# A smaller load of constants: the small table on ScalarE's queue, identity and masked distances made by GpSimd

## The chip, the cores and the metric

The kernel runs on all 8 cores of one Trainium2 chip. Each core works on its own rows and exchanges nothing with the others. A core has five engines with instruction streams of their own: TensorE (PE, matrix products; its weight loads are PEld), VectorE (DVE), ScalarE (ACT), GpSimd (POOL) and SyncE (SP), which here does nothing but issue transfers. Sixteen DMA engines per core move data between the chip's memory (HBM) and the on-chip memory (SBUF). The metric is the device time of one execution in microseconds, that of the slowest core. "Before" is 269.76 us, the median of three runs.

## The reference, cut to what matters

One layer of a decoder: a prompt of 1024 tokens and eight samples of 4 new tokens, all in fp32.

```python
def block(x, c, ...):
    mod = (silu(c) @ w_ada + b_ada)                       # 6 kinds of shift, scale, gate
    h = rms_norm(x, g1) * (1 + sc1) + sh1
    u, q, k, v, ga, gb = split(h @ w_in)
    a = pool_mix(u, prefix, pos, w_pool, pool_scale)      # trailing means over 2, 4, 8, 16 tokens
    o = attention(q, k, v, sinks)                         # window of 128 keys
    merged = sigmoid(ga) * (a @ w_a) + sigmoid(gb) * (o @ w_b)
    x = x + gt1 * (merged @ w_out)
    h2 = rms_norm(x, g2) * (1 + sc2) + sh2
    return x + gt2 * (relu(h2 @ w_up) ** 2 @ w_down)      # then a final rms_norm

def attend(q, k, v, dist, valid, sinks):
    s = einsum(q, k) * scale - slopes * dist              # ALiBi: a penalty by distance
    s = where(valid, s, -1e30)                            # valid: 0 <= dist < 128 and pos_k >= 0
    m = maximum(max(s), sink)
    p = exp(s - m)
    return (p / (sum(p) + exp(sink - m))) @ v
```

## The kernel before

Core i takes prompt tokens 128 i to 128 i + 127 (`OWN`), the 128 tokens before them as a halo for keys and values (`HALO`), and sample i with its 4 tokens. Features lie on the 128 partitions, tokens along the free axis, so nearly every weight of the layer passes through every core once.

**The weights are one stream.** They are cut on the host into 77 blocks of 1 MB (`BLOCKS`, 128 partitions x 2048 floats), in the order in which they are used. SyncE issues them one after another into `ring`, which has 14 places (`RING`). From the fifteenth block on it first waits until the block that held the place has been used up (`block_used`). TensorE waits for each block by its place's semaphore (`landed(i)`). Some blocks of `w_ada` are multiplied by VectorE instead (`sweep`, `sweep_half`).

**Ahead of the stream** SyncE issues `small` (230 floats per partition) and `xT` in two halves. `small` holds the conditioning `c`, biases, norm gains, sinks, the flag `halo` (0 on core 0, which has no tokens before its own, and 1 on the others) and, in its last 128 columns, the 128x128 identity `ident`, which TensorE uses to transpose. Behind the block `("gate", 1)`, the nineteenth of the stream, SyncE issues `table` (1280 floats per partition): its first 256 columns are `dist`, the distance from each own token to each key of the halo and of its own, with 1e33 (`MASKED`) where the key is not seen; behind them lie the sample's bias, pooling state, cached keys and values, and `w_pool`.

**At the start** ScalarE waits for `small` (`small_in`), takes the sigmoid of `c` (`c_sig`) and then squares the first half of `xT`. VectorE makes `c_pad` from `c_sig`, folds the squares, and TensorE sums them over the partitions with `ones`. GpSimd sets constants (`ones`, `choose`, `c_pad` to zero) and signals `const_done`, for which VectorE, TensorE and ScalarE wait once each. Then it waits for `table` and does the pooling.

**Where the constants are used:** `ident` at each transposition (first in `pair_turn(0)`), `dist` in VectorE's scores, `stt(probs[:, h, :], of_table("dist"), -slope, psum...)` at L768, and `halo` in `pooling_inputs`.

The stages in their order: modulation and input projection (`pair_rows`, `first`), gates, scores and softmax, pooling, the branches `a` and `b`, `out`, `up_first` and `up`, `down` (L630, 16 blocks), and the last normalisation, after which SyncE sends `y`.

Of the kernel before, what the change touches and what calls it, by code (L numbers as in the profile page):

```python
# [14 lines left out]
ALU = mybir.AluOpType  # L15
# [143 lines left out]
def decoder_step(nc, a, out):  # L159
    ctx = ExitStack()  # L160
    with ctx:  # L161
        def sb(name, shape):
            return ctx.enter_context(nc.sbuf_tensor(name, shape, F32))
# [51 lines left out]
        probs_s = sb("probs_s", [P, 2, 2 * SAMPLE_ROWS])  # L215
        spare = sb("spare", [P, 1])
        psum = ctx.enter_context(nc.psum_tensor("psum", [P, 8, 512], F32))
# [18 lines left out]
        small_in, table_in = sem("small_in"), sem("table_in")  # L236
        const_done, c_sig_done, c_done = sem("const_done"), sem("c_sig_done"), sem("c_done")
        sq_act, sq_folded, ss1_done, root1_done = sem("sq_act"), sem("sq_folded"), sem("ss1_done"), sem("root1_done")
# [48 lines left out]
        def _(sp):  # L287
            sp.dma_start(small[:, :], a["small"]).then_inc(small_in, 16)
            for half in range(2):
                ks = slice(half * DK // 2, (half + 1) * DK // 2)  # L290
                sp.dma_start(xT[:, ks, :], a["x"][:, ks, :]).then_inc(x_in[half], 16)  # L291
            for i in range(len(BLOCKS)):
                if i >= RING:

                    name, count = block_used(i - RING)
                    sp.wait_ge(signal[name], count)
                sp.dma_start(ring[:, i % RING, :], a["weights"][i]).then_inc(slot_in[i % RING], 16)  # L297
                if i == BLOCK_AT["gate", 1]:
                    sp.dma_start(table[:, :], a["table"]).then_inc(table_in, 16)

# [339 lines left out]
        def _(dve):  # L640
# [122 lines left out]

            dve.wait_ge(table_in, 16)
            for h in (0, 1, 4, 5, 2, 3, 6, 7):
                slope = 2.0 ** (-8.0 * (h + 1) / NH)
                dve.wait_ge(scores_done, NH // 2 + NH // 2 * (h % G // 2))
                stt(probs[:, h, :], of_table("dist"), -slope, psum[:, 4 + h // 2, (h % 2) * 2 * P:(h % 2 + 1) * 2 * P], ALU.mult, ALU.add).then_inc(scored, 1)  # L768
# [138 lines left out]
        def _(act):  # L907
            fn = nc.scalar.activation

            act.wait_ge(small_in, 16)  # L910
            fn(c_sig[:, :, :], of_small("c").rearrange("p (k r) -> p k r", r=2), ACT.Sigmoid).then_inc(c_sig_done, 1)
# [143 lines left out]
        def _(pool):  # L1055
# [6 lines left out]
            for r in range(2):  # L1062
                nc.gpsimd.memset(choose[:, r, r:r + 1], 1.0)
            nc.gpsimd.memset(c_pad[:, :, :], 0.0).then_inc(const_done, 1)

# [167 lines left out]
```

## Time and profile before

| | us |
|---|---|
| median of three runs | 269.76 (268.77 to 270.81) |
| the profiled execution, its own time | 267.63 |
| its span, first to last instruction, slowest core (core 1) | 265.8 |
| spans of the eight cores | 264.1 to 265.8 |
| TensorE busy | 231.5 (87% of the span) |
| VectorE, ScalarE, GpSimd busy | 119.2, 45.1, 22.0 |
| moved by DMA | 83.80 MB, mean 315 GB/s |

The profile is one execution; its own time is 1.8 us above its span and 2.1 us below the median of the runs. Busy shares are means over stages. Which engine sets the pace is read from what the others wait for, stage by stage.

### The profile page before, as it was taken

To read this page: it belongs to the slowest core of one execution; us is meant where nothing else is said; L and a number is where in the kernel's file an instruction comes from. 1 tells how busy PE (TensorE), PEld (TensorE's weight loads), DVE (VectorE), ACT (ScalarE), POOL (GpSimd) and SP (SyncE) were. 2 spreads that over 40 slices of the span, in tenths; PEclk is the share of its full clock that TensorE was granted. 3 is DMA by queue.
4 is the path that set the end of the run, shared out by engine and by line. 5 is a ranking of instruction groups with operands and counts; after the bars stand their busy time and mean duration, and the time that the engine had idled before them with its cause. 6 is when DMAs were issued, how large, how long until landed. Compare 5 with 4: busy or idle time off the path is not lost.

```text
span 265.8 us, 5333 instructions; the slowest of 8 cores (264.1 to 265.8 us)
## 1 busy us (share of the span) xinstructions
PE 231.5 (87%) x2315; PEld 218.6 (82%) x2315; DVE 119.2 (45%) x255; ACT 45.1 (17%) x124; POOL 22.0 (8%) x47
## 2 busy tenths in 40 slices
PE   0277988799997999999879997799999999999890
PEld 0156878699987979899779996799999999999790
DVE  0557372713499597896542036233115015060043
ACT  2320101042238213011200010133110000000051
POOL 1000000000290001913000000000000000000040
PEclk9999999999999999999999999999999999999998
DMA  6999999999999999999999999999999999999602
GB/s 136 329 325 348 338 340 343 346 341 338 331 344 353 329 325 343 329 344 338 341 345 341 332 348 311 337 332 353 338 332 345 343 345 345 340 333 341 202 5 81
DMA packets 13072, 83.80 MB, mean 315 GB/s; under 512 B 1912, under 2 KB 2680, under 8 KB 3192
## 3 DMA queue, kind: packets, MB, share of 16 engines
q1 hardware_dynamic: 13048, 83.46, 93.3%
q8 instruction: 18, 0.29, 0.4%
q14 instruction: 6, 0.05, 0.0%
HBM read 82.58 MB, written 0.87 MB: 314 GB/s over the span
## 4 chain that ended last, share of the span: by engine, by line
DMA 51%; PE 30%; SPq 16%; DVE 1%; issue 1%; ACT 0%; DVEq 0%
DMA ring<-in_weights 51%; SPq L297 15%; PE psum L394 12%; PE psum L538 6%; PE psum L600 6%; PE psum L630 3%; PE psum L512 1%; PE psum L499 1%; PE psum L342 1%; DVE inv L900 0%; PE psum L406 0%; SPq L291 0%; DVE x L904 0%; PE psum L569 0%; DVEq L161 0%
## 5 line engine op out<-in xcount | busy, mean ns | idle before, releaser
L630 PE MATMUL psum<-wide,ring 128*128 128x132 f32 x512 | 58.2, 276 | 0.7 <-DMA ring<-in_weights 0.7
L630 PEld LDWEIGHTS psum<-wide,ring 128*128 128x128 f32 x512 | 57.8, 190 | 1.2 <-DMA ring<-in_weights 1.2
L600 PE MATMUL psum<-pair,ring 128*128 128x132 f32 x384 | 45.1, 278 | 5.6 <-DMA ring<-in_weights 5.5
L600 PEld LDWEIGHTS psum<-pair,ring 128*128 128x128 f32 x384 | 43.8, 190 | 6.6 <-DMA ring<-in_weights 6.5
L696 DVE SCALAR_TENSOR_TENSOR early<-ring,c_pad,early 128x512 f32<-128x512 f32 (+1 forms) x36 | 31.1, 910 | 23.3 <-DMA ring<-in_weights 23.3
L435 PE MATMUL psum<-early,ring 128*128 128x132 f32 (+2 forms) x256 | 35.4, 296 | 5.2 <-DMA ring<-in_weights 4.0
L435 PEld LDWEIGHTS psum<-early,ring 128*128 128x128 f32 x256 | 32.9, 190 | 7.6 <-DMA ring<-in_weights 6.0
L394 PE MATMUL psum<-early,ring 128*128 128x132 f32 x160 | 19.4, 279 | 1.6 <-DMA ring<-in_weights 1.6
L394 PEld LDWEIGHTS psum<-early,ring 128*128 128x128 f32 x160 | 18.4, 190 | 2.5 <-DMA ring<-in_weights 1.9
L696 DVE SCALAR_TENSOR_TENSOR pair<-ring,c_pad,pair 128x1024 f32<-128x1024 f32 x14 | 17.8, 1275 | 0.0
L721 DVE TENSOR_TENSOR mod<-psum,small 128x8 f32<-128x8 f32 x8 | 1.3, 166 | 34.0 <-PE psum L376 19.9
L394 PE MATMUL psum<-mT,ring 128*128 128x132 f32 x128 | 14.9, 277 | 0.0
L394 PEld LDWEIGHTS psum<-mT,ring 128*128 128x128 f32 x128 | 14.6, 190 | 0.2 <-issue 0.2
L394 PE MATMUL psum<-pair,ring 128*128 128x132 f32 x128 | 14.6, 276 | 0.0
L394 PEld LDWEIGHTS psum<-pair,ring 128*128 128x128 f32 x128 | 14.5, 190 | 0.0
L451 PE MATMUL psum<-pair,ones 128*128 128x260 f32 x4 | 2.4, 714 | 11.8 <-DVE pair L659 11.8
L710 DVE SCALAR_TENSOR_TENSOR pair<-ring,c_pad,pair 128x512 f32<-128x512 f32 x18 | 12.2, 744 | 0.0
L1093 POOL TENSOR_TENSOR acc<-pair 128x132 f32<-128x132 f32 x2 | 1.0, 514 | 131.5 <-ACT pair L1050 128.1
L451 PEld LDWEIGHTS psum<-pair,ones 128*128 128x128 f32 x4 | 1.0, 310 | 12.5 <-issue 10.7
L406 PE MATMUL psum<-ring,c_pad 128*32 128x128 f32 x224 | 9.0, 317 | 2.4 <-DMA ring<-in_weights 2.4
L947 ACT ACTIVATE ada_row<-psum 128x256 f32<-128x256 f32 x2 | 0.8, 385 | 58.7 <-PE psum L342 58.7
L406 PEld LDWEIGHTS psum<-ring,c_pad 128*32 128x32 f32 x224 | 7.0, 127 | 4.3 <-issue 3.6
(168 smaller groups left out, 205.1 us busy)
## 6 DMA issues: line engine op xcount, KB each, us to landing
ring<-in_weights SPq DMA_DIRECT2D x77, 1024.0 KB, 33.6
xT<-in_x SPq DMA_DIRECT2D x2, 520.0 KB, 7.5
table<-in_table SPq DMA_DIRECT2D x1, 640.0 KB, 32.7
out_y<-x SPq DMA_DIRECT2D x1, 330.0 KB, 2.3
out_y<-x SPq DMA_DIRECT2D x1, 198.0 KB, 2.3
small<-in_small SPq DMA_DIRECT2D x1, 115.0 KB, 2.3
out_u<-ub SPq DMA_DIRECT2D x1, 68.0 KB
out_k<-kT SPq DMA_DIRECT2D x1, 64.0 KB
```

Of the source, the lines that this page charges most:

```text
L297: sp.dma_start(ring[:, i % RING, :], a["weights"][i]).then_inc(slot_in[i % RING], 16)
L342: last = mm(psum[32 * q:32 * q + 32, 3, 0:n], choose[:, r, :], product[:, r, q * n:(q + 1) * n], start=r == 0 and kind != "gate2", stop=r ...
L394: last = mm(to[:, 0:n], w[:, k, :], x[:, k, cols], start=k == 0, stop=k == DK - 1)
L406: last = mm(psum[32 * col:32 * col + 32, 3, 0:P], c_pad[:, k, :], w[:, kk, col, :], start=kk == 0 and (h == 0 or q in HALF_SWEPT), stop=k ...
L435: last = mm(psum[:, bank, cols], w[:, j, kk, :], hT[:, k, FROM[name[0]]:NX], start=k == 0 and cols.start == 0, stop=k == DK - 1, skip_grou ...
L451: last = mm(psum[:, 0, 0:NX], ones[:, :], x_sq[:, half * DK // 2, :], start=half == 0, stop=half == 1)
L499: last = nc.tensor.transpose(psum[:, 4 + 2 * kv + b, g * P:(g + 1) * P], probs[:, kv * G + g, b * P:(b + 1) * P], ident)
L538: last = mm(to[:, 0:NQ], w[:, k, :], x[:, k, :], start=k == 0, stop=k == NG - 1)
L600: last = mm(psum[:, bank, cols], w[:, j, kk, :], h2[:, k, :], start=k == 0 and cols.start == 0, stop=k == DK - 1, skip_group_check=True)
L630: last = mm(psum[:, bank, at:at + NQ], w[:, k, :], hid[:, f, :], start=f == 0, stop=f == FK - 1)
L696: product = stt(to[:, r, :], w, c_pad[:, k, r:r + 1], to[:, r, :], ALU.mult, ALU.add)
L710: product = stt(half_product[:, r, :], w[:, k, :], c_pad[:, k, r:r + 1], half_product[:, r, :], ALU.mult, ALU.add)
```

## The change

Two transfers become smaller and one of them changes its queue. SyncE no longer issues `small`. ScalarE issues its first 102 columns as its first instruction; the identity columns are not loaded. Of `table` the columns behind `dist` are loaded. GpSimd makes the identity from `ones` with one affine select ahead of `const_done`, and then `dist` with an iota, two affine selects and, for the halo's columns, a maximum with 1e33 where the flag `halo` is 0. VectorE waits for the new semaphore `dist_done` ahead of the scores.

```diff
-        spare = sb("spare", [P, 1])
+        spare, no_halo = sb("spare", [P, 1]), sb("no_halo", [P, 1])
...
         @block.sync
         def _(sp):
-            sp.dma_start(small[:, :], a["small"]).then_inc(small_in, 16)
             for half in range(2):
...
                 if i == BLOCK_AT["gate", 1]:
-                    sp.dma_start(table[:, :], a["table"]).then_inc(table_in, 16)
+                    loaded = slice(TABLE["dist"].stop, TABLE["all"])
+                    sp.dma_start(table[:, loaded], a["table"][:, loaded]).then_inc(table_in, 16)
...
             dve.wait_ge(table_in, 16)
+            dve.wait_ge(dist_done, 1)
             for h in (0, 1, 4, 5, 2, 3, 6, 7):
...
         @block.scalar
         def _(act):
             fn = nc.scalar.activation
 
+            loaded = slice(0, SMALL["ident"].start)
+            act.dma_start(small[:, loaded], a["small"][:, loaded]).then_inc(small_in, 16)
             act.wait_ge(small_in, 16)
...
         @block.gpsimd
-            nc.gpsimd.memset(c_pad[:, :, :], 0.0).then_inc(const_done, 1)
+            chain.step(nc.gpsimd.memset(c_pad[:, :, :], 0.0))
+            nc.gpsimd.affine_select(ident, ones[:, :], [[-1, P]], ALU.is_equal, 0.0, base=0, channel_multiplier=1).then_inc(const_done, 1)
+
+
+            dist, behind = of_table("dist"), [[-1, HALO + OWN]]
+            chain.step(nc.gpsimd.iota(dist, behind, base=HALO, channel_multiplier=1, allow_small_or_imprecise_dtypes=True))
+            chain.step(nc.gpsimd.affine_select(dist, dist, behind, ALU.is_ge, MASKED, base=HALO, channel_multiplier=1))
+            chain.step(nc.gpsimd.affine_select(dist, dist, [[1, HALO + OWN]], ALU.is_ge, MASKED, base=WIN - 1 - HALO, channel_multiplier=-1))
+            pool.wait_ge(small_in, 16)
+            chain.step(nc.gpsimd.tensor_scalar(no_halo[:, :], of_small("halo"), -MASKED, MASKED, ALU.mult, ALU.add))
+            nc.gpsimd.tensor_scalar(dist[:, 0:HALO], dist[:, 0:HALO], no_halo[:, :], None, ALU.max).then_inc(dist_done, 1)
```

SyncE's queue up to the last weight block, as a difference of the two orders (sizes are partitions x floats):

```order
 L286 UNCONDITIONAL_BRANCH
-L288 DMA small<-in_small 128x230
-L291 DMA xT<-in_x 128x1040 x2
-L297 DMA ring<-in_weights 128x2048 x19
-L299 DMA table<-in_table 128x1280
-L297 DMA ring<-in_weights 128x2048 x58
+L290 DMA xT<-in_x 128x1040 x2
+L296 DMA ring<-in_weights 128x2048 x19
+L299 DMA table<-in_table 128x1024
+L296 DMA ring<-in_weights 128x2048 x58
```

The two halves of `xT` and all weight blocks move up by one place, and `table` is 256 floats per partition shorter.

ScalarE's first instructions before (`pair` is the buffer of the squares here, `spare` a throwaway):

```order
L911 ACT_TABLE_LOAD
L911 ACTIVATE c_sig<-small 128x16
L913 ACTIVATE pair<-xT 128x1040
L932 ACT_TABLE_LOAD
L932 ACTIVATE spare<-small 128x1
```

And with the change:

```order
L912 DMA small<-in_small 128x102
L914 ACT_TABLE_LOAD
L914 ACTIVATE c_sig<-small 128x16
L916 ACTIVATE pair<-xT 128x1040
L935 ACT_TABLE_LOAD
```

The issue of `small` now stands ahead of the table load; all behind it is in its old order.

GpSimd from its last constants to the first step of the pooling, before (an `ISA` row sets up the engine's code and computes nothing):

```order
L1063 MEMSET choose 128x1 x2
L1064 MEMSET c_pad 128x256
L1067 COPY ub<-table 128x4x15
L1075 ISA
L1075 TENSOR_TENSOR win_a<-ub 128x4x161
```

And with the change:

```order
L1066 MEMSET choose 128x1 x2
L1067 MEMSET c_pad 128x256
L1068 ISA
L1068 AFFINE_SELECT small<-ones 128x128
L1072 IOTA table 128x256
L1073 AFFINE_SELECT table<-table 128x256
L1074 AFFINE_SELECT table<-table 128x256
L1076 TENSOR_SCALAR no_halo<-small 128x1
L1077 TENSOR_SCALAR table<-table,no_halo 128x128
L1080 COPY ub<-table 128x4x15
L1088 TENSOR_TENSOR win_a<-ub 128x4x161
```

Six instructions stand between the constants and the pooling, `const_done` is signalled by the first of them, and the `ISA` row has moved from the pooling to the identity.

## Rows read from the trace of the kernel before

**Rows 1.** The page: the span, and the DMA engines' busy share in 40 slices.

```profile
span 265.8 us, 5333 instructions; the slowest of 8 cores (264.1 to 265.8 us)
...
DMA  6999999999999999999999999999999999999602
```

**Rows 2.** Stretches of core 1: busy us by engine, clock, DMA share, GB/s.

```profile
0.00:5.00 5.00, 0.00 (x0) 0.00 (x0) 0.17 (x1) 1.50 (x2) 0.95 (x11) 1.00 0.56 96
2.00:251.20 249.20, 223.10 (x2246) 210.55 (x2246) 113.44 (x235) 39.22 (x107) 18.27 (x30) 1.00 0.99 334
...
168.90:250.40 81.50, 81.50 (x738) 80.49 (x738) 21.86 (x35) 7.46 (x18) 0.00 (x0) 1.00 0.99 337
```

**Rows 3.** DMA issues by line: size of each, median us from issue to landing.

```profile
table<-in_table SPq DMA_DIRECT2D x1, 640.0 KB, 32.7
...
small<-in_small SPq DMA_DIRECT2D x1, 115.0 KB, 2.3
```

**Rows 4.** SyncE's queue in order of time: start us, us, what.

```profile
0.72 0.38 SPq L288 DMA_DIRECT2D small<-in_small  x1
1.16 0.89 SPq L291 DMA_DIRECT2D xT<-in_x  x2
2.09 36.12 SPq L297 DMA_DIRECT2D ring<-in_weights  x19
38.26 2.40 SPq L299 DMA_DIRECT2D table<-in_table  x1
```

**Rows 5.** TensorE of core 1 in order of time, 155 to 256 us.

```profile
168.87 1.62 PE L600 MATMUL psum<-pair,ring 128*128 128x132 f32 x12 [1.41 <-DMA ring<-in_weights]
...
249.38 1.08 PE L342 MATMUL psum<-early,choose 128*32 128x256 f32 x16
251.19 1.17 PE L630 MATMUL psum<-wide,ring 128*128 128x132 f32 x8 [0.73 <-DMA ring<-in_weights]
```

**Rows 6.** TensorE of core 0, its last wait for a weight block.

```profile
168.26 1.62 PE L600 MATMUL psum<-pair,ring 128*128 128x132 f32 x12 [1.48 <-DMA ring<-in_weights]
```

**Rows 7.** Core 1, TensorE's waits for weight blocks: us in total, times, longest.

```profile
PE psum L600 <- DMA ring<-in_weights: 5.5, 4, 1.9
PE psum L435 <- DMA ring<-in_weights: 4.0, 3, 1.7
PE psum L406 <- DMA ring<-in_weights: 2.4, 3, 1.1
PE psum L394 <- DMA ring<-in_weights: 1.6, 2, 0.8
```

**Rows 8.** All engines in order of time, the first 24 us.

```profile
0.72 1.28 ACT L911 ACT_TABLE_LOAD   x1 [0.72 <-PEq L1219]
...
1.23 0.31 POOL L1064 MEMSET c_pad<- 128x256 f32 x1
...
3.08 0.22 ACT L911 ACTIVATE c_sig<-small 128x16 f32<-128x16 f32 x1 [1.07 <-DMA small<-in_small]
3.40 0.17 DVE L654 TENSOR_TENSOR c_pad<-c_sig,small 128x16 f32<-128x16 f32 x1 [3.40 <-ACT c_sig L911]
8.29 1.07 ACT L913 ACTIVATE pair<-xT 128x1040 f32<-128x1040 f32 x1 [5.00 <-DMA xT<-in_x]
...
9.39 0.70 DVE L658 TENSOR_TENSOR pair<-pair 128x520 f32<-128x520 f32 x1 [5.82 <-ACT pair L913]
...
14.13 3.64 PE L406 MATMUL psum<-ring,c_pad 128*32 128x128 f32 x64
```

**Rows 9.** GpSimd's work by form: count, busy us, mean ns of one.

```profile
L1080 POOL TENSOR_SCALAR dT<-win_a 128x128 f32<-128x128 f32 x2 | 1.1, 530 | 0.1
...
L1075 POOL TENSOR_TENSOR win_b<-win_a 128x477 f32<-128x477 f32 x1 | 1.0, 979 | 0.1
```

**Rows 10.** GpSimd and VectorE around the arrival of the large table.

```profile
71.03 0.23 POOL L1067 COPY ub<-table 128x60 f32<-128x60 f32 x1 [69.49 <-DMA table<-in_table]
71.35 1.26 POOL L1075 TENSOR_TENSOR win_a<-ub 128x644 f32<-128x644 f32 x1
...
72.83 2.74 DVE L768 SCALAR_TENSOR_TENSOR wide<-table,psum 128x256 f32<-128x256 f32 x8 [3.35 <-PE psum L481]
```

More of the change, by code:

```diff
@@ L236, in decoder_step @@
         small_in, table_in = sem("small_in"), sem("table_in")
-        const_done, c_sig_done, c_done = sem("const_done"), sem("c_sig_done"), sem("c_done")
+        const_done, c_sig_done, c_done, dist_done = sem("const_done"), sem("c_sig_done"), sem("c_done"), sem("dist_done")
         sq_act, sq_folded, ss1_done, root1_done = sem("sq_act"), sem("sq_folded"), sem("ss1_done"), sem("root1_done")
```

## The prediction, made before the changed kernel ran

> **What bounds the kernel now.** I read the page first. The DMA engines are busy in nine tenths or more of every slice from the second to the 37th of 40 [rows 1]. A table of stretches makes this exact: from 2.0 to 251.2 us they are busy to 0.99 and bring 334 GB/s, while before 5 us they are busy to 0.56 only [rows 2]. So the weights are one transfer without a gap, and every byte ahead of a block delays it. The reader should then ask whether that delay reaches the end, because TensorE is busy too: between 168.9 and 250.4 us it is busy for 81.50 of 81.50 us [rows 2]. The list of TensorE's instructions answers this. At 168.87 us it had waited 1.41 us for a weight block, then it worked without a pause until 250.46, and at 251.19 it had waited 0.73 us for another block [rows 5]. Core 0 shows the same at its place: its last wait of this kind, 1.48 us, ends at 168.26 us, and the rest is TensorE's own work [rows 6]. Ahead of that TensorE waits for blocks in every stage: 4 + 3 + 3 + 2 waits, 13.5 us in all [rows 7]. The weight stream up to about 168 us therefore sets when the long run of TensorE starts, and the run has a fixed length. If all blocks land earlier by some amount, both the start of this run and the landing at 251.19 move by that amount, and so does the end.
>
> **What the change removes.** The table shrinks from 1280 to 1024 floats per partition and the small one from 230 to 102, so 128 x (256 + 128) x 4 B = 196,608 B less of 83.80 MB. Both lie ahead of the block that lands at 168.87 us; the table landed by 71 us [rows 10]. At 334 GB/s [rows 2] these bytes are worth 0.59 us. This is the main term, and it needs nothing but a full queue. The large table's part is 0.39 us of it, the small one's 0.20 us.
>
> The second term is the issue. SyncE spent from 0.72 to 1.16 us on `small`, and `xT` and all blocks stand behind it [rows 4]. They now start 0.44 us sooner. This counts in full only if the DMA engines had nothing to do in that time. But they were then moving `small` itself: its 115 KB at 334 GB/s fill 0.35 of the 0.44 us. On the other side the engines are idle for 2.2 of the first 5 us [rows 2], and some of that lies between the first packets and the full stream. The bounds are 0 and 0.44 us; I take 0.1, near the 0.44 - 0.35 = 0.09 us that the rows leave uncovered, and keep 0.44 for the range.
>
> **What it adds on ScalarE.** One transfer is issued ahead of the table load. SyncE needed 0.38 us for the same one [rows 4], so the table load of 1.28 us ends at 0.72 + 0.38 + 1.28 = 2.4 us. Behind it wait the sigmoid and then the squares of `xT`. The sigmoid started at 3.08 us, when `small` had landed 2.3 us after its issue [rows 3, 8], so the 0.38 us are hidden by that wait. If `small` lands later than before, because it now shares the engines with `xT`, the squares have cover until `xT` lands at about 7.9 us (8.29 less 0.44) [rows 8].
>
> The Trainium skill speaks against this edit in one point: "DMA: Bandwidth & Descriptors", section "Specifications", wants 512 B per piece for full rate and has a read-modify-write below it, and a row of the small table is now 408 B where it was 920 B. If by that page the 51 KB went at half the rate, which is my estimate, the sum would be 0.15 us smaller. No run so far shows a load with such rows.
>
> **What it adds on GpSimd.** `const_done` was signalled when the memset of `c_pad` ended, at 1.54 us [rows 8]. Now an affine select of 128x128 stands ahead of it. The trace has none. The nearest row from below is the 0.31 us of a 128x256 memset, from above the 0.98 us of a two-input operation over 128x477 [rows 8, 9]; I take the 0.53 us of a one-input operation over 128x128 [rows 9], which with a step between gives 2.2 us. VectorE's `c_pad` waited for the sigmoid until 3.40 us, its next work began at 9.39 us, and TensorE first reads `c_pad` at 14.13 us [rows 8]. So the signal may come up to 7 us later at no cost. Once that cover is gone, TensorE starts later, and its 13.5 us of waits for blocks [rows 7] take that up before the end moves.
>
> The four operations for `dist` (an iota, two selects of 128x256, a maximum of 128x128) and one on a single column follow. By the same rows each of the large ones lies between 0.31 and 0.98 us, so the five end by about 6 us, or a little after `small` has landed. VectorE uses `dist` at 72.83 us, after a wait for TensorE's scores [rows 10], so its new wait has a cover of more than 60 us. The `ISA` row moves to the identity. Ahead of the pooling it cost nothing visible: the copy ended at 71.26 us and the next operation began at 71.35 us [rows 10].
>
> For that row the Trainium skill, "GPSIMD Engine Reference", section "Instruction dispatch", has about 6 us on the first call of freshly loaded code. By this page `const_done` would come at about 8.2 us rather than 2.2 us, still ahead of VectorE's next work; the sum stays, but the cover shrinks from 7 us to 1 us, and the chance that the start is late grows. The 0.09 us in the trace of before speaks against it.
>
> **The sum.** 0.59 + 0.1 = 0.7 us sooner: span 265.8 to 265.1, the profiled execution 267.63 to 266.9. The three runs have their median 2.1 us above the profiled one, and I carry the difference over: 269.76 - 0.7 = 269.1 us. That is 0.26%; a measurement of this kernel tells about 1% from no change, and the three runs themselves span 2.0 us.
>
> **Rivals.**
>
> *First, the time is hidden anyway.* TensorE is the bound in 81.5 us of the span [rows 2], and a core whose last wait for a block was shorter than 0.7 us cannot gain all of it there. For: at 251.19 us the wait was only 0.73 us. Against: that wait stays as long as the one at 168.87 us moves by the same amount, and this one was 1.41 us [rows 5]. It would give 269.5 to 269.8 us.
>
> *Second, the whole 0.44 us of the issue count*, and the start is smoother, because `xT` no longer stands behind the small table. Then 0.59 + 0.44 = 1.03 us: 268.7 us. For: the DMA engines are far from full before 5 us [rows 2]. Against: the bytes of `small` still go through them.
>
> *Third, slower: the small table is late on its new queue.* SyncE's queue is full from 2 us on, and a transfer that has to wait its turn among the blocks takes 32.7 us from issue to landing, as the large table did [rows 3]. If the DMA engines served ScalarE's transfer behind SyncE's, `small` would land at 0.72 + 32.7 = 33.4 us. ScalarE runs in order, so the squares of `xT`, which ran at 8.29 us, would wait, and with them all of TensorE, for 25 us. Of that 13.5 us are taken up by the waits for blocks [rows 7]; the other 11.8 us reach the end: 269.1 + 11.8 = 280.9 us. It decides once `small` lands after 8.3 + 13.5 = 21.8 us. Against it: at 0.72 us nothing is queued ahead on either queue, and `small` needed 2.3 us.
>
> *Fourth, the change does not do what it says*: the changed order shows both shorter loads, so the bytes do go; only the issue may gain nothing, which is 0.59 us and inside the forecast.
>
> **How the numbers follow.** The forecast, with the fourth case, 0.66 (269.1 us, between 268.7 and 269.4 on the same runs). Hidden anyway 0.20. The whole issue gained, or more, 0.09; of this 0.05 beyond 1%, from something at the start that these rows do not show. Small table late, or the identity far beyond its cover, 0.05, all of it slower by over 1%. So faster by over 1% 0.05, within 1% 0.90, slower 0.05. The range takes the lowest run of before less the whole 1.03 us, 267.7, and the highest run less a little, 270.7; what lies outside is the late table and the unexplained gain, and runs that scatter more than these three.
>
> **What would show it.** In the profile of the changed kernel: 0.20 MB less moved; `xT` issued at about 0.72 us and the first block at about 1.65 us; `small` landed well ahead of `xT`; the sigmoid at 3 to 5 us; the affine select ended by 2 to 3 us and the last operation on `dist` by 8 us; VectorE's scores still released by TensorE; DMA share 0.99 until the last block; TensorE's last long run starting 0.7 us sooner than 168.87 us and as long as before. The prediction is wrong if the DMA engines show a gap, if TensorE's first matmul is later than 14.13 us by more than its later waits can take, or if the granted clock falls below the 1.00 of the stretch from 168.9 to 250.4 us [rows 2], which would lengthen a run that no load can shorten.

## The result and the profile after

The changed kernel took 267.32 us (median of 22 runs, 266.59 to 282.10), the kernel before 268.77 us (22 runs, 267.06 to 288.18). The ratio is 0.9949 with a 95% interval of 0.9927 to 0.9971: half a per cent faster, about 1.4 us. The profiled execution took 267.1 us, its span is 265.4 us on the slowest core, core 0, and 262.3 to 265.4 us on all eight. Executions in which some cores ran at a lower granted clock are in the medians and their ranges, but not in the ratios and means.

One core of one execution scatters by about 1 us, as much as the effect. The experiments below therefore also use the *mean core*: the mean of the eight spans of an execution, averaged over the runs, as its difference to the kernel before in the same batch, with its standard error. Each batch ran on another chip, with the kernel before beside it, whose mean core differs between them (265.29, 264.98, 265.29 and 265.14 us). The changed kernel's own mean core is 264.29 us in the runs above and 264.14 and 264.04 us below; 264.2 stands for it where a batch has none of its own.

The first lines of the page, which answer to [rows 1], and then a table of stretches of core 1, the core of [rows 2] (busy us of the engines, clock, DMA share, GB/s):

```profile
span 265.4 us, 5343 instructions; the slowest of 8 cores (262.3 to 265.4 us)
...
DMA  7999999999999999999999999999999999999502
...
DMA packets 13072, 83.60 MB, mean 315 GB/s; under 512 B 2040, under 2 KB 2680, under 8 KB 3192
```

```profile
0.00:5.00 5.00, 0.00 (x0) 0.00 (x0) 0.00 (x0) 1.28 (x1) 2.35 (x15) 1.00 0.49 113
2.00:251.20 249.20, 226.09 (x2260) 213.66 (x2261) 114.08 (x237) 39.75 (x107) 20.14 (x35) 0.99 0.99 333
168.20:250.40 82.20, 81.82 (x740) 80.63 (x740) 21.87 (x35) 7.87 (x19) 0.00 (x0) 1.00 0.98 334
```

The bytes are gone: 83.60 MB instead of 83.80. The stream has no gap, 0.99 as before. The first 5 us bring 113 GB/s instead of 96 on this core; the means of the eight cores are 137 and 129, so most of that difference is this core's own.

SyncE's queue, answering to [rows 4] (start, us, what):

```profile
0.80 0.86 SPq L290 DMA_DIRECT2D xT<-in_x  x2
1.70 35.44 SPq L296 DMA_DIRECT2D ring<-in_weights  x19
37.19 2.68 SPq L299 DMA_DIRECT2D table<-in_table  x1
```

Here the first block is issued at 1.70 us; it was 2.09. The sizes and the times to landing, answering to [rows 3] (KB, median us):

```profile
table<-in_table SPq DMA_DIRECT2D x1, 512.0 KB, 32.2
...
small<-in_small ACTq DMA_DIRECT2D x1, 51.0 KB, 4.9
```

All engines of core 0 in order of time, the first 12 us, answering to [rows 8] (start, us, what, and in brackets the wait and what ended it):

```profile
0.80 0.40 ACTq L912 DMA_DIRECT2D small<-in_small  x1
...
1.23 1.28 ACT L914 ACT_TABLE_LOAD   x1 [1.23 <-PEq L1232]
...
1.69 0.29 POOL L1068 TENSOR_SCALAR_AFFINE_SELECT small<-ones 128x128 f32<-128x128 f32 x1
...
1.95 0.34 POOL L1072 IOTA table<- 128x256 f32 x1
2.44 0.40 POOL L1073 TENSOR_SCALAR_AFFINE_SELECT table<-table 128x256 f32<-128x256 f32 x1
2.98 0.40 POOL L1074 TENSOR_SCALAR_AFFINE_SELECT table<-table 128x256 f32<-128x256 f32 x1
5.71 0.21 ACT L914 ACTIVATE c_sig<-small 128x16 f32<-128x16 f32 x1 [3.20 <-DMA small<-in_small]
5.83 1.05 ACT L916 ACTIVATE pair<-xT 128x1040 f32<-128x1040 f32 x1
...
6.13 0.61 POOL L1077 TENSOR_SCALAR table<-table,no_halo 128x128 f32<-128x128 f32 x1
...
11.97 1.93 PE L406 MATMUL psum<-ring,c_pad 128*32 128x128 f32 x32
```

The small table now lands 4.9 us after its issue instead of 2.3, and the squares follow the sigmoid without a wait for `xT`: the cover of the small table, which the prediction put at some 5 us, is used up. Still TensorE's first `c_pad` products come at 11.97 us. [rows 8] is core 1; core 0 before had them at 12.26 us:

```profile
12.26 1.93 PE L406 MATMUL psum<-ring,c_pad 128*32 128x128 f32 x32
```

So TensorE starts 0.3 us sooner on this core, and 0.4 us sooner in the mean of the eight (12.92 and 12.50 us). GpSimd has `dist` ready at 6.74 us.

TensorE's last waits for blocks, first core 0 and then core 1, answering to [rows 6] and [rows 5]:

```profile
167.79 1.62 PE L600 MATMUL psum<-pair,ring 128*128 128x132 f32 x12 [1.20 <-DMA ring<-in_weights]
...
196.92 43.36 PE L630 MATMUL psum<-wide,ring 128*128 128x132 f32 x384
241.43 7.47 PE L630 MATMUL psum<-wide,ring 128*128 128x132 f32 x64 [1.15 <-DMA ring<-in_weights]
```

```profile
167.25 1.62 PE L600 MATMUL psum<-pair,ring 128*128 128x132 f32 x12 [0.96 <-DMA ring<-in_weights]
...
171.72 11.07 PE L600 MATMUL psum<-pair,ring 128*128 128x132 f32 x96 [0.38 <-DMA ring<-in_weights]
...
197.02 50.56 PE L630 MATMUL psum<-wide,ring 128*128 128x132 f32 x448
```

Core 0 was 0.47 us sooner at 167.79 than in [rows 6] and then lost more to a wait at 241.43 that it did not have before; core 1 was 1.62 us sooner than in [rows 5]. The stream sets both, but by which block differs from core to core and from execution to execution, which is why one core proves little.

GpSimd and VectorE where the large table arrives, answering to [rows 10]:

```profile
69.48 0.23 POOL L1080 COPY ub<-table 128x60 f32<-128x60 f32 x1 [62.73 <-DMA table<-in_table]
69.80 1.26 POOL L1088 TENSOR_TENSOR win_a<-ub 128x644 f32<-128x644 f32 x1
...
71.41 2.74 DVE L769 SCALAR_TENSOR_TENSOR wide<-table,psum 128x256 f32<-128x256 f32 x8 [2.90 <-PE psum L481]
```

VectorE's scores are released by TensorE as before; the new wait for `dist` costs nothing.

### The profile page after: what moved, and what is told of

Read it like the earlier page. It is cut to its first block, busy times and chain, and to the rows that moved or that the text cites. A ratio compares the mean times of both kernels' runs of the same rounds, so it can differ in the third digit from the quotient of the medians.

```text
span 265.4 us, 5343 instructions; the slowest of 8 cores (262.3 to 265.4 us)
## 1 busy us (share of the span) xinstructions
PE 233.6 (88%) x2315; PEld 221.1 (83%) x2315; DVE 119.3 (45%) x255; ACT 45.0 (17%) x124; POOL 24.2 (9%) x53
## 2 busy tenths in 40 slices
DMA packets 13072, 83.60 MB, mean 315 GB/s; under 512 B 2040, under 2 KB 2680, under 8 KB 3192
## 4 chain that ended last, share of the span: by engine, by line
DMA 50%; PE 32%; SPq 14%; DVE 1%; issue 1%; ACT 0%; DVEq 0%
DMA ring<-in_weights 50%; SPq L296 14%; PE psum L394 11%; PE psum L630 6%; PE psum L600 6%; PE psum L538 4%; PE psum L435 3%; PE psum L342 1%; PE psum L512 1%; PE psum L406 0%; PE psum L353 0%; DVE inv L901 0%; DVE x L905 0%; SPq L290 0%; PE psum L569 0%
## 5 line engine op out<-in xcount | busy, mean ns | idle before, releaser
L600 PE MATMUL psum<-pair,ring 128*128 128x132 f32 x384 | 46.4, 283 | 4.7 <-DMA ring<-in_weights 4.7
L600 PEld LDWEIGHTS psum<-pair,ring 128*128 128x128 f32 x384 | 45.3, 196 | 5.3 <-DMA ring<-in_weights 5.2
L435 PE MATMUL psum<-early,ring 128*128 128x132 f32 (+2 forms) x256 | 37.1, 305 | 4.5 <-DMA ring<-in_weights 4.5
L435 PEld LDWEIGHTS psum<-early,ring 128*128 128x128 f32 x256 | 34.5, 199 | 6.8 <-DMA ring<-in_weights 5.3
L394 PEld LDWEIGHTS psum<-early,ring 128*128 128x128 f32 x160 | 18.4, 190 | 2.6 <-DMA ring<-in_weights 2.0
L394 PE MATMUL psum<-pair,ring 128*128 128x132 f32 x128 | 14.6, 276 | 0.0
L394 PEld LDWEIGHTS psum<-pair,ring 128*128 128x128 f32 x128 | 14.5, 190 | 0.0
L406 PE MATMUL psum<-ring,c_pad 128*32 128x128 f32 x224 | 8.4, 295 | 2.9 <-DMA ring<-in_weights 2.9
L406 PEld LDWEIGHTS psum<-ring,c_pad 128*32 128x32 f32 x224 | 6.3, 117 | 4.9 <-issue 3.4
L693 DVE TENSOR_SCALAR early<-ring,c_pad 128x512 f32<-128x512 f32 (+1 forms) x8 | 4.2, 560 | 12.5 <-DMA ring<-in_weights 12.5
## 6 DMA issues: line engine op xcount, KB each, us to landing
table<-in_table SPq DMA_DIRECT2D x1, 512.0 KB, 32.2
```

The lines of the kernel that those rows point to most:

```text
L394: last = mm(to[:, 0:n], w[:, k, :], x[:, k, cols], start=k == 0, stop=k == DK - 1)
L406: last = mm(psum[32 * col:32 * col + 32, 3, 0:P], c_pad[:, k, :], w[:, kk, col, :], start=kk == 0 and (h == 0 or q in HALF_SWEPT), stop=k ...
L435: last = mm(psum[:, bank, cols], w[:, j, kk, :], hT[:, k, FROM[name[0]]:NX], start=k == 0 and cols.start == 0, stop=k == DK - 1, skip_grou ...
L600: last = mm(psum[:, bank, cols], w[:, j, kk, :], h2[:, k, :], start=k == 0 and cols.start == 0, stop=k == DK - 1, skip_group_check=True)
L693: product = ts(to[:, r, :], w, c_pad[:, k, r:r + 1], None, ALU.mult)
```

## The experiments

Theory A: the gain is the bytes and SyncE's first place, 0.44 us of issue that counts in full. Theory B: it is the bytes alone (0.6 us) and scatter. Theory C: it is TensorE's earlier start. Diffs are against the changed kernel, but for `queue_only`; "+1.0 us" means above it.

**Parts of the change.** `full_again` and `full_third` are the changed kernel. `table_only` loads all of `small` by SyncE in the first place, with the identity in it, and only shortens `table`. `both_short_sp` has both short loads, `small` still in SyncE's first place. `queue_only` is the kernel before with one change, `small` loaded whole on ScalarE's queue; GpSimd makes no constants in it.

> The change as it is, timed once more beside the others. Bytes theory (196,608 B less at the stream's 334 GB/s, and nothing else that counts): 0.6 us less than before, ratio 0.998, and the mean span of the cores about 0.55 us less. Start theory (xT lands 1 to 2 us sooner, TensorE starts 2 us sooner, and part of that reaches the end): 1.4 us less, ratio 0.995, as first measured.

> Only the large table is shorter and GpSimd makes the distances; the small table is loaded whole by SyncE ahead of xT, identity included. Bytes theory: 131,072 B less, 0.39 us less than before (ratio 0.9985). Start theory: the same 0.39 us, since nothing at the start changes, so about 1.0 us less gain than the whole change.

```diff
+            sp.dma_start(small[:, :], a["small"]).then_inc(small_in, 16)
...
-            act.dma_start(small[:, loaded], a["small"][:, loaded]).then_inc(small_in, 16)
...
-            chain.step(nc.gpsimd.memset(c_pad[:, :, :], 0.0))
-            nc.gpsimd.affine_select(ident, ones[:, :], [[-1, P]], ALU.is_equal, 0.0, base=0, channel_multiplier=1).then_inc(const_done, 1)
+            nc.gpsimd.memset(c_pad[:, :, :], 0.0).then_inc(const_done, 1)
```

> Both tables are short and GpSimd makes identity and distances, but SyncE still issues the small table ahead of xT. Bytes theory: 0.6 us less than before, the same as the whole change within 0.1 us. Start theory: xT and TensorE start only 0.2 us sooner, so 0.6 us less, and the whole change is 0.8 us better than this one.

```diff
+            sp.dma_start(small[:, loaded], a["small"][:, loaded]).then_inc(small_in, 16)
...
-            act.dma_start(small[:, loaded], a["small"][:, loaded]).then_inc(small_in, 16)
```

> Only the queue changes: ScalarE issues the whole small table, identity included; the large table is loaded whole. No byte less. Bytes theory: no change, 0 to 0.1 us less. Start theory: xT lands 1 to 2 us sooner, and the time is about 0.8 us less than before.

Against the kernel before:

```diff
-            sp.dma_start(small[:, :], a["small"]).then_inc(small_in, 16)
...
+            act.dma_start(small[:, :], a["small"]).then_inc(small_in, 16)
```

> The change as it is, timed beside the three that follow. From the runs so far: mean span of the cores 264.2, 1.05 us below before; time 267.3, ratio 0.995.

| kernel | median us | ratio to before, 95% | mean core to before |
|---|---|---|---|
| full_again | 266.61 | 0.9932 [0.9908, 0.9955] | -1.15 ± 0.11 |
| full_third | 267.37 | 0.9956 [0.9935, 0.9978] | -1.25 ± 0.13 |
| table_only | 268.51 | 0.9989 [0.9964, 1.0014] | -0.35 ± 0.22 |
| both_short_sp | 268.90 | 0.9989 [0.9960, 1.0018] | -0.29 ± 0.12 |
| queue_only | 268.33 | 0.9991 [0.9966, 1.0016] | -0.57 ± 0.14 |

The three parts are each too small for the ratio of the slowest core; the mean core separates them. The table's bytes give 0.35, where 0.39 were worked out. The queue alone, without a byte less, gives 0.57. With the small table's 65 KB, 0.20 by arithmetic, that is 1.12 us and meets the whole. But `both_short_sp`, which loads as little as the change, gives 0.29 ± 0.12 and not 0.59: no gain from the shorter small table shows while it stays in SyncE's first place, though against `table_only` alone the error, 0.25, is too large to tell. From there to `full_again` not a byte changes, and it gives 0.86 ± 0.11. Theory B falls. Core 1 of `both_short_sp` shows the first place, and the landing of the same 51 KB there:

```profile
0.80 0.38 SPq L289 DMA_DIRECT2D small<-in_small  x1
1.24 0.90 SPq L292 DMA_DIRECT2D xT<-in_x  x2
...
2.84 0.21 ACT L914 ACTIVATE c_sig<-small 128x16 f32<-128x16 f32 x1 [0.76 <-DMA small<-in_small]
```

**The price of a place.** Four transfers of 8 KB into a buffer that nothing reads: ahead of `xT` (`lead4`), between `xT` and the weights (`between4`), and on ScalarE's queue ahead of `small` (`act_lead4`).

> The changed kernel with four loads of 8 KB each (16 rows of 512 B) issued by SyncE ahead of xT. Their 32 KB are 0.1 us of the stream; their issues delay xT and all blocks by 4 x 0.44 = 1.8 us. First-issue theory (the DMA engines idle until the first large transfer is issued, and that moment shifts the whole stream): mean span of the cores 1.8 us above the changed kernel's 264.2, about 266.0. Bytes theory: 0.1 us above.

```diff
+            for i in range(4):
+                sp.dma_start(probe[:, i, :], a["small"][0:16, 0:128]).then_inc(probe_in, 16)
             for half in range(2):
```

> The same four small loads, but between xT and the first weight block. xT is issued as early as in the changed kernel, the blocks 1.8 us later. First-issue theory: no more than 0.1 us above the changed kernel (264.2 in the mean of the cores), because xT's 1.06 MB keep the engines busy until after 5 us and the blocks are queued by 3.5 us. Theory that every issue ahead of the blocks counts: 1.8 us above. TensorE theory (what counts is that xT lands and TensorE starts sooner): 0 to 0.1 us above.

```diff
                 sp.dma_start(xT[:, ks, :], a["x"][:, ks, :]).then_inc(x_in[half], 16)
+            for j in range(4):
+                sp.dma_start(probe[:, j, :], a["small"][0:16, 0:128]).then_inc(probe_in, 16)
```

> The changed kernel with four small transfers (16 x 512 B each) issued on ScalarE's queue ahead of the small table; on SyncE's queue the same four cost 1.65 us of the mean core. Theory, that only a place on SyncE's queue ahead of xT counts: within 0.2 us of the changed kernel (mean core 264.2), although the small table is issued some 1.7 us later. Rival, that the price was of the transfers' packets or of the small table's delay and not of SyncE's place: +1.0 to +1.65 us (265.2 to 265.9).

```diff
+            for i in range(4):
+                act.dma_start(probe[:, i, :], a["small"][0:16, 0:128]).then_inc(probe_in, 16)
             act.dma_start(small[:, loaded], a["small"][:, loaded]).then_inc(small_in, 16)
```

`lead4` took 269.34 us, ratio 1.0042 [1.0026, 1.0058], mean core +0.90 ± 0.19 to before. Taken from the changed kernel's mean core of 264.2 us in other batches its 265.88 is +1.7 us, and by the differences to before +2.1: 0.4 to 0.5 us for each place, the full issue. From 2 to 4 us the DMA engines bring 46 GB/s in `lead4` and 222 in the changed kernel (means of eight cores). `between4` took 268.98 us, 1.0005 [0.9972, 1.0038], mean core -0.21 ± 0.16: +0.6 to +1.0 us for four places, which no expectation had. A kernel with eight of them there (`between8`) did not fit into SBUF and gave no time. `act_lead4` took 268.45 us, 0.9999 [0.9976, 1.0021], mean core +0.05 ± 0.11: +1.0 to +1.25 us with SyncE's queue untouched, where theory A expected 0.2 at most. Their starts, `lead4` on core 3 and `act_lead4` on core 7:

```profile
0.80 1.77 SPq L291 DMA_DIRECT2D probe<-in_small  x4
...
2.62 0.89 SPq L294 DMA_DIRECT2D xT<-in_x  x2
...
3.55 28.12 SPq L300 DMA_DIRECT2D ring<-in_weights  x16
```

```profile
0.80 2.31 ACTq L915 DMA_DIRECT2D probe<-in_small  x4
...
3.13 0.90 ACTq L917 DMA_DIRECT2D small<-in_small  x1
...
14.53 0.21 ACT L919 ACTIVATE c_sig<-small 128x16 f32<-128x16 f32 x1 [9.18 <-DMA small<-in_small]
```

In `lead4` `xT` is issued 1.82 us later and all blocks with it. In `act_lead4` SyncE's issues stand where they were, but the small table is issued at 3.13 us, then takes 11.4 us beside a full queue, and ScalarE starts at 14.53 us. So its span does not separate the packets from the late start, and it takes away from theory A the claim that a place on SyncE's queue is the only thing that counts.

**TensorE's start.** `late_squares` lets ScalarE square twice more into a free buffer; `small_late` issues the small table only when the second half of `xT` has landed.

> The changed kernel, with ScalarE squaring the first half of xT two more times into a buffer that nobody reads, ahead of the squares that count. No transfer changes. VectorE's folding and TensorE's first products come about 2.1 us later, at the time that they had before the change. TensorE theory: what the earlier start of xT gave is lost, about 0.5 to 0.8 us above the changed kernel. First-issue theory: nothing, within 0.1 us, since TensorE waits for blocks later on and takes that up.

```diff
+            for i in range(2):
+                fn(wide[:, i * 1040:(i + 1) * 1040].rearrange("p (k t) -> p k t", k=DK // 2), xT[:, 0:DK // 2, :], ACT.Square)
             fn(x_sq[:, 0:DK // 2, :], xT[:, 0:DK // 2, :], ACT.Square).then_inc(sq_act, 1)
```

> The changed kernel, but ScalarE issues the small table only when the second half of xT has landed, at about 8.5 us, into engines that SyncE has filled. If ScalarE's queue is served side by side, it lands 2.5 to 6 us later, the squares come at about 13 us in place of 6, and TensorE starts about 7 us later; its waits for blocks (13.5 us in all) take that up, so the end moves by less than 0.3 us. If SyncE's queue goes first, it lands after 32 us like the large table, at about 40 us, TensorE starts 34 us later, and the time is 15 to 20 us longer.

```diff
+            act.wait_ge(x_in[1], 16)
             act.dma_start(small[:, loaded], a["small"][:, loaded]).then_inc(small_in, 16)
```

`late_squares` took 267.76 us, 0.9976 [0.9958, 0.9993], mean core -0.71 ± 0.16: 264.27 us, level with the changed kernel's 264.2, but some 0.5 less below its own before than the changed kernel in its batches; this run alone does not decide. `small_late` took 267.94 us, 0.9972 [0.9939, 1.0006], mean core -0.70 ± 0.11, +0.5 us. Core 0 of `small_late`:

```profile
8.20 0.38 ACTq L913 DMA_DIRECT2D small<-in_small  x1
...
17.74 0.22 ACT L915 ACTIVATE c_sig<-small 128x16 f32<-128x16 f32 x1 [7.85 <-DMA small<-in_small]
...
23.68 0.42 PEld L406 LDWEIGHTS psum<-ring,c_pad 128*32 128x32 f32 x12 [0.66 <-issue]
```

TensorE starts 11.7 us later than in the changed kernel (11.97 us) and the end moves by 0.5, a little more than the 0.3 allowed for. On core 0 TensorE's waits for blocks fall from 14.8 to 4.7 us in all and take up most of it, as the prediction's third rival had it. And with SyncE's queue full the small table still landed 9.5 us after its issue, not 32: ScalarE's queue is served beside SyncE's, not behind it.

**Where a place stops counting.** `small_behind_x` and its repeat put the short small table on SyncE's queue behind `xT`; `x_whole` loads `xT` in one transfer; `x_on_act` gives `xT` to ScalarE, so that the first block is SyncE's first issue.

> The changed kernel, but SyncE issues the small table, behind xT and ahead of the first weight block; ScalarE issues nothing. First-issue theory: what was gained is the first place in SyncE's queue, not ScalarE's queue, so this equals the changed kernel within 0.2 us (mean span 264.2). Theory that a second queue as such helps, because it is served side by side: the gain of the queue is lost, 0.6 us above.

```diff
                 sp.dma_start(xT[:, ks, :], a["x"][:, ks, :]).then_inc(x_in[half], 16)
+            sp.dma_start(small[:, loaded], a["small"][:, loaded]).then_inc(small_in, 16)
...
-            act.dma_start(small[:, loaded], a["small"][:, loaded]).then_inc(small_in, 16)
```

> The same kernel as small_behind_x: the short small table on SyncE's queue behind xT. If the 0.5 us over the changed kernel was real, mean core 264.7 again; if it was scatter, 264.3 by the bytes alone.

> The changed kernel with xT loaded by one transfer (8320 B per partition in one piece, one semaphore) in place of two halves. First-issue theory: the first issue is as early, so no change within 0.1 us; the squares come about 2 us later, which late_squares showed to cost nothing. If the pieces of 4160 B are what keeps the stream at 0.22 MB per us between 4 and 7 us, where it later does 0.33, the whole stream gains up to 1 us.

```diff
-            for half in range(2):
-                ks = slice(half * DK // 2, (half + 1) * DK // 2)
-                sp.dma_start(xT[:, ks, :], a["x"][:, ks, :]).then_inc(x_in[half], 16)
+            sp.dma_start(xT[:, :, :], a["x"]).then_inc(x_in[0], 16)
...
-            dve.wait_ge(x_in[1], 16)
+            dve.wait_ge(x_in[0], 16)
```

> The changed kernel with both halves of xT on ScalarE's queue too, behind the small table: SyncE's first instruction is now the first weight block, two issues sooner. Theory, that every place ahead of the blocks on SyncE's queue counts at 0.41 us each: 0.8 us sooner than the changed kernel (mean core 263.4), if xT's delay beside the blocks stays within the waits of TensorE. Rival, that a place counts only while nothing has been given to the DMA engines, so that the second to last do not: 0 to 0.4 us sooner. Rival from the other side: xT shares the engines with the blocks, lands 5 us or more later, and the start of TensorE eats the gain: 0 or some tenths slower.

```diff
-            for half in range(2):
-                ks = slice(half * DK // 2, (half + 1) * DK // 2)
-                sp.dma_start(xT[:, ks, :], a["x"][:, ks, :]).then_inc(x_in[half], 16)
...
             act.dma_start(small[:, loaded], a["small"][:, loaded]).then_inc(small_in, 16)
+            for half in range(2):
+                ks = slice(half * DK // 2, (half + 1) * DK // 2)
+                act.dma_start(xT[:, ks, :], a["x"][:, ks, :]).then_inc(x_in[half], 16)
```

| kernel | median us | ratio to before, 95% | mean core to before |
|---|---|---|---|
| small_behind_x | 268.60 | 0.9979 [0.9948, 1.0009] | -0.64 ± 0.12 |
| small_behind_x_again | 267.48 | 0.9958 [0.9935, 0.9981] | -0.65 ± 0.16 |
| x_whole | 267.50 | 0.9960 [0.9926, 0.9994] | -1.24 ± 0.11 |
| x_on_act | 268.65 | 0.9967 [0.9940, 0.9995] | -0.65 ± 0.07 |

Core 5 of `x_on_act` at the start:

```profile
0.80 21.35 SPq L293 DMA_DIRECT2D ring<-in_weights  x14
1.23 0.94 ACTq L912 DMA_DIRECT2D xT<-in_x  x2
...
13.89 1.07 ACT L916 ACTIVATE pair<-xT 128x1040 f32<-128x1040 f32 x1 [4.90 <-DMA xT<-in_x]
```

The blocks are issued 0.9 us sooner than in the changed kernel and it gains nothing; by the differences to before it stands 0.55 us worse, with `xT`'s squares some 7 us later (means of eight cores). `x_whole` saves a place behind the first and gains nothing either. So it is the first transfer's issue that counts in full; a place behind it gains nothing when removed, and four there cost 0.6 to 1.0 us. `small_behind_x` leaves `xT` in the first place, loses 0.6 us of the gain and keeps half of it, and so does its repeat. Of the 0.65 us kept, `both_short_sp` has 0.29 with the same bytes, so the first place gives about 0.35 ± 0.17 here (two chips); the other half of the 1.2 us needs the small table off SyncE's queue.

The traces show the stream itself, one execution each. The sixth to the fourteenth weight block come ahead of `table` and wait for no place in `ring`, so a later start of TensorE cannot hold them up. Their landings, as means of the eight cores, agree within 0.17 us in three traces of the changed kernel. Against the mean of these three they land 0.49 us later before, 0.41 in `both_short_sp`, 1.87 in `lead4`, 0.62 in `act_lead4` and 0.65 in `between4`; but 0.09 in `late_squares`, -0.04 in `x_whole`, and 0.06 and 0.09 in `small_behind_x` and its repeat. So in the stream the first place is worth its 0.44 us, whatever the size of the small table in it. In `act_lead4` and `between4` the stream itself is late although `xT` is issued as early as in the changed kernel. And the 0.6 us that `small_behind_x` loses do not lie in these landings.

**Two prices at once, side by side.** The batches differ, so the changed kernel, `late_squares` and `lead4` ran together once more, on a fifth chip.

> The changed kernel itself, beside the two kernels below on the same chip, as their measure. Mean core 1.15 to 1.25 us below the kernel before, as twice already.

> ScalarE squares three times over, so that TensorE starts some 2 us later, and nothing is changed on any queue. If the gain is the first packet's and the bytes', it stands with the changed kernel (within 0.15 us of its mean core). If the earlier start of TensorE is part of the gain, it stands 0.4 to 0.6 us above it: its first run stood 0.71 below before, against 1.15 and 1.25 of the changed kernel in other batches.

> Four small transfers ahead of xT on SyncE's queue, beside the changed kernel on the same chip. By a price of 0.41 to 0.44 us for each place: mean core 1.65 to 1.8 us above the changed kernel. By a price of which part lies in the packets, as the same transfers on ScalarE's queue suggest: the same 1.65 to 2.1 us. If a place were worth less than 0.3 us: under 1.2 us.

Here the granted clock was 0.84 to 0.95 on every core, before too, so these numbers stand only beside each other. Core 0 and core 7 of `full_fourth` (span, mean clock):

```profile
core 0: 276.7 us, clock 0.894
...
core 7: 269.5 us, clock 0.918
```

The mean cores were 274.77 ± 0.13 before, 274.33 ± 0.15 for `full_fourth`, 274.27 ± 0.12 for `late_squares_again` and 276.17 ± 0.16 for `lead4_again`. The mean of `full_fourth` leaves out one of its eight executions, of 293.19 us with clocks down to 0.845; with it the mean is 274.96 ± 0.65. Without it the late start costs nothing (-0.06 ± 0.19), against theory C, and a place costs 0.46 us (1.84 ± 0.22 for four), for theory A. The second agrees with `lead4` at the full clock; the first holds at this clock alone. The change itself gives only 0.44 ± 0.20 there; why less than elsewhere stays open.

**A large early transfer.** `early_megabyte` brings one weight block more, behind the fifth, into a buffer that is free then.

> The changed kernel with one more load of 1.05 MB behind the fifth weight block, into a buffer that is free until the scores. It prices a byte in the middle of the stream: 1,048,576 B at 334 GB/s are 3.1 us, so by the bytes theory the mean span of the cores is 3.1 us above the changed kernel's 264.2. If TensorE's own work hid part of the stream, it would be less.

```diff
                 sp.dma_start(ring[:, i % RING, :], a["weights"][i]).then_inc(slot_in[i % RING], 16)
+                if i == 4:
+                    sp.dma_start(wide[:, 0:BLOCK], a["weights"][0]).then_inc(probe_in, 16)
```

It took 285.06 us, ratio 1.0636 [1.0615, 1.0657], some 17 us and more than five times what its bytes explain; but that ratio sets executions with clocks of 0.87 to 0.93 against executions of before at 0.97 and more. The eight spans of this kernel with a clock of 0.97 or more average 267.4 ± 0.3 us, 3.2 us above the changed kernel's 264.2 (3.6 by the differences to before), where 1 MB at 334 GB/s is 3.1. So a byte in the full stream costs about what the prediction's main term needs; the rest goes with the clock, and is read at the end.

## Why the prediction was wrong

The forecast was 269.1 us, between 267.7 and 270.7; the time was 267.32, below the range. The direction and the limit named (the weight stream) were right. Two steps failed.

**The anchor.** The step "I carry the difference over: 269.76 - 0.7 = 269.1" set the forecast on the median of three runs. With 22 runs that median is 268.77, and 268.72, 268.81 and 268.27 in the first, third and fourth batch of experiments, so three runs stood 1.0 us too high; the scatter of 2.0 us that the prediction names was the warning. This is more than half of the miss of 1.8 us: from 268.77 the same sum gives 268.1. The lower end of the range stood on the same three runs, whose lowest is 268.77 us; that of the 22 is 267.06.

**The second term of the sum, the issue.** "The bounds are 0 and 0.44 us; I take 0.1" was too small. The queue alone measured 0.57 ± 0.14 with the old bytes and 0.86 ± 0.11 with the short loads, a place ahead of `xT` cost 0.4 to 0.5, and the weight blocks ahead of the table landed 0.49 us sooner than before. The reason given, that the DMA engines "were then moving `small` itself", failed: they were busy to 0.56 before 5 us [rows 2], and `both_short_sp`, with 65 KB less in the first place, landed these blocks within 0.1 us of before and gained 0.29 for both tables, where 0.59 were worked out. So the issue counted in full. The second rival, "the whole 0.44 us of the issue", 1.03 us, given 0.09, had this step right, and the mean core gained 1.15 ± 0.11 and 1.25 ± 0.13. That its sum comes close is in part luck: it counts the 0.20 us of the small table's bytes, which did not show in the first place, and lacks the part that stays open below.

**The first term, the bytes**, held for the large table, 0.35 ± 0.22 for 0.39, and for a whole megabyte, 3.2 ± 0.3 for 3.1. The small table's 0.20 did not show in SyncE's first place; it fits only in the sum with the queue, where no run shows it by itself.

**What stays open.** The kernels whose small table comes late or stands behind `xT` (`small_behind_x` twice, `small_late`, `x_on_act`) all lie 0.5 to 0.6 us above the changed kernel by the differences to before, and `act_lead4` 1.0 to 1.25, though no small transfer stands in SyncE's first place. For `small_behind_x` and `small_late` the changed kernel ran in the same batch; the others are compared across chips. A late start of TensorE would be one cause, but `x_whole` starts 1.8 us later at no cost in that same batch, and `late_squares` cost some 0.5 by one measure and nothing by two others. Half of the gain is thus tied to the small table on a queue of its own, early; the cause is not shown.

**The costs added.** The affine select took 0.29 us, just under the lower bound of 0.31, and ended at 1.98 us (2.2 forecast); `dist` was ready at 6.74 us, inside 8. The sigmoid came at 5.71 us, beyond "3 to 5": beside `xT` the small table needed 4.9 us, and it did not land "well ahead of `xT`". No cost of this shows, since TensorE's first `c_pad` products were 0.4 us sooner all the same.

**Short rows and the first call.** The read-modify-write penalty of the Trainium skill, "DMA: Bandwidth & Descriptors", section "Specifications", does not show here: the 408 B packets of the small table took 24 ns at the median in `both_short_sp` and in the changed kernel, packets of 512 B 27 ns, and the 920 B packets before 42 ns. The 6 us of the Trainium skill, "GPSIMD Engine Reference", section "Instruction dispatch", did not show either: the select began at 1.69 us, 0.08 us after the memset ended, the first three operations on `dist` had ended by 3.38 us, and no row of GpSimd was that long.

**The rivals.** Hidden anyway: no, since core 0 and core 1 waited for blocks again after 168 us, so the stream still sets the end. Late small table: it was 4.9 us, not 32, and even with the sigmoid at 17.7 us (`small_late`) the end moved by 0.5 only; the mechanism that the rival supposed, ScalarE's transfer behind SyncE's, did not show. The change does what it says. No experiment beat the changed kernel; `x_whole` equals it.

## What to carry to other kernels

Where a stream of transfers sets the time, ask what is issued ahead of the first large transfer: here each such issue cost its 0.4 to 0.5 us in full, even for 8 KB, while the DMA engines were far from full. Moving the small table to another engine's queue, early, paid. Bytes in the middle of the full stream cost their size by its rate; the 65 KB taken out of the first small transfer showed no gain. Do not put a forecast of some tenths of a per cent on a median of three.

## What the hardware showed that was not expected

With one megabyte more near the start 40 of the 48 core spans of six executions had a mean clock below 0.97; before, on the same chip, it was 35 of 176. Core 2 of `early_megabyte` in stretches, and then core 2 of the changed kernel:

```profile
12.00:20.00 8.00, 5.66 (x74) 4.04 (x75) 4.67 (x10) 1.35 (x3) 0.00 (x0) 0.97 0.99 333
20.00:60.00 40.00, 35.58 (x324) 32.98 (x323) 17.78 (x36) 2.03 (x5) 0.00 (x0) 0.79 1.00 340
60.00:200.00 140.00, 139.60 (x1233) 133.42 (x1232) 71.41 (x164) 28.99 (x83) 19.02 (x30) 0.81 1.00 337
200.00:260.00 60.00, 60.00 (x529) 60.00 (x529) 16.81 (x22) 3.57 (x10) 0.00 (x0) 0.99 0.88 299
```

```profile
60.00:200.00 140.00, 132.03 (x1357) 125.83 (x1356) 74.23 (x168) 30.07 (x89) 18.26 (x30) 1.00 1.00 339
```

From 60 to 200 us the clock is 0.81 instead of 1.00. It is 0.81 in each of eight shorter stretches between them too, of 2 to 10 us, so it is a steady level of its own and no mixture of full and half clock; by the trace's clock records all eight cores fell to it between 39 and 41 us and left it between 202 and 205 us. TensorE is then busy for 139.60 of 140 us with 1233 products instead of 1357, so it becomes the bound itself, and the span grows to 283.8 us. From 12 to 20 us TensorE had worked for 5.66 us, against 5.17 on core 2 of the changed kernel and 5.04 to 6.01 on its eight cores. In the stretch just before the fall to 0.81, first `early_megabyte` and then the changed kernel, both core 2:

```profile
30.00:40.00 10.00, 8.50 (x88) 8.14 (x89) 3.16 (x10) 0.88 (x2) 0.00 (x0) 0.67 1.00 336
```

```profile
30.00:40.00 10.00, 9.39 (x99) 8.74 (x89) 6.22 (x14) 0.88 (x2) 0.00 (x0) 1.00 1.00 346
```

TensorE had no more work there than in the kernel that kept its clock; what made the chip lower it is not shown. Also not expected: a transfer on ScalarE's queue lands after 9.5 us beside a full SyncE queue, on which the table needs 32.2.
